# The experts' down product as three half-precision products, its weights through the staging ring

**Trace summary.** One profiled execution on the slowest core, in us unless ns is written; L12 is line 12 of the kernel. 1 busy time (PEld: TensorE's weight loads), 2 busy tenths in 40 slices (PEclk: granted clock), 3 DMA queues, 4 the chain that ended last, 5 costly groups with the idle time before them and its releaser, 6 DMA issues.

```text
span 1391.1 us, 18879 instructions
## 1 busy us (share of the span) xinstructions
PE 1147.7 (83%) x7025; PEld 631.0 (45%) x7026; DVE 573.3 (41%) x979; ACT 477.4 (34%) x811; POOL 99.9 (7%) x110
## 2 busy tenths in 40 slices
PE   4699859849999999998689999509999999999900
PEld 1255436625555556565233444304455545555400
DVE  1644243243323232324814352644634454445357
ACT  1433233142333333334002122304655464455334
POOL 0000000000000000000010001131010001010032
PEclk9799869858999999999589999759999999999965
DMA  9765110028123030108911110565997988978355
GB/s 335 283 227 183 46 46 0 9 73 290 48 55 91 12 97 9 48 18 213 262 53 47 61 60 31 161 252 189 392 340 253 346 308 278 360 263 331 113 196 184
DMA packets 127224, 228.23 MB, mean 164 GB/s; under 512 B 10339, under 2 KB 49024, under 8 KB 126999
## 3 DMA queue, kind: packets, MB, share of 16 engines
q1 hardware_dynamic: 113096, 191.83, 41.2%
q0 software_dynamic: 7168, 21.06, 4.5%
q10 hardware_dynamic: 6896, 14.45, 2.7%
HBM read 193.48 MB, written 33.85 MB: 163 GB/s over the span
## 4 chain that ended last, share of the span: by engine, by line
PE 67%; DVE 8%; DMA 4%; ACT 4%; issue 2%; SPq 2%; POOL 1%; POOLq 0%; DVEq 0%; ACTq 0%
PE banks L1879 8%; PE banks L1990 8%; PE banks L1604 4%; PE banks L1606 4%; PE banks L1605 4%; PE banks L1954 4%; PE banks L1956 4%; PE banks L1955 4%; PE banks L2000 3%; PE banks L1808 2%; PE banks L2013 2%; PE banks L1727 2%; PE banks L1856 2%; PE banks L1779 1%; DMA arena<-slot_rows,ids 1%
## 5 line engine op out<-in xcount | busy, mean ns | idle before, releaser
L1466 DVE SCALAR_TENSOR_TENSOR arena<-arena 128x2048 f16<-128x2048 f32 x64 | 143.8, 2288 | 103.7 <-ACT arena L996 103.7
L1604 PE MATMUL banks<-arena 128*128 128x384 f16 (+4 forms) x536 | 176.6, 329 | 1.4 <-DVE arena L1124 1.4
L1605 PE MATMUL banks<-arena 128*128 128x384 f16 (+4 forms) x536 | 176.2, 329 | 0.0
L1606 PE MATMUL banks<-arena 128*128 128x384 f16 (+4 forms) x536 | 176.2, 329 | 0.0
L996 ACT ACTIVATE arena<-arena 128x2048 f16<-128x2048 f32 x64 | 119.0, 1911 | 47.9 <-DMA arena<-in_moe_w_up_dram 22.3
L1879 PE MATMUL banks<-arena 128*128 128x512 f32 x256 | 118.6, 624 | 0.0
L1990 PE MATMUL banks<-arena 128*128 128x512 f32 x256 | 113.7, 597 | 0.0
L1954 PE MATMUL banks<-arena 128*128 128x512 f16 x256 | 97.9, 383 | 2.6 <-DVE arena L1494 2.6
L1955 PE MATMUL banks<-arena 128*128 128x512 f16 x256 | 97.8, 382 | 0.0
L1956 PE MATMUL banks<-arena 128*128 128x512 f16 x256 | 97.8, 382 | 0.0
L1879 PEld LDWEIGHTS banks<-arena 128*128 128x128 f32 x256 | 50.5, 200 | 62.6 <-issue 62.6
(11 more groups left out here) (342 smaller groups left out, 1623.0 us busy)
## 6 DMA issues: line engine op xcount, KB each, us to landing
arena<-in_moe_w_gate_dram SPq DMA_DIRECT2D x32, 1024.0 KB, 6.9
arena<-in_moe_w_up_dram SPq DMA_DIRECT2D x32, 1024.0 KB, 9.5
arena<-in_moe_w_down_dram SPq DMA_DIRECT2D x16, 2048.0 KB, 12.6
arena<-in_w_ada_dram SPq DMA_DIRECT2D x12, 2048.0 KB, 12.3
arena<-in_w_in_dram SPq DMA_DIRECT2D x18, 512.0 KB, 6.1
slot_rows<-arena SPq DMA_DIRECT2D x2, 4096.0 KB, 20.0
slot_rows<-arena ACTq DMA_DIRECT2D x32, 256.0 KB, 7.3
out_dram<-arena SPq DMA_DIRECT2D x15, 512.0 KB, 3.3
```

Source lines behind the costliest of these rows:

```text
L1466: v.scalar_tensor_tensor(out=w_lo[s][p // 2][:, part], in0=stage[p], scalar=WS, in1=w_hi[s][p // 2][:, part], op0=ALU.mult, op1=ALU.subtra ...
L1604: mm(out, hTh[:, k, tok], wh(k), start=(first and k == ks[0]), stop=False)
L1605: mm(out, hTh[:, k, tok], wl(k), start=False, stop=False)
L1606: done = mm(out, hTl[:, k, tok], wh(k), start=False, stop=(last and k == ks[-1]))
```

**Timings so far.**

| | us |
|---|---|
| time, median of 3 runs | 1392.66 (1388.19 to 1393.68) |
| the profiled execution's own time | 1392.78 |
| its span in the trace | 1391.1 |
| TensorE busy | 1147.7 (83%) |
| TensorE weight loads | 631.0 (45%) |
| VectorE busy | 573.3 (41%) |
| ScalarE busy | 477.4 (34%) |
| GpSimd busy | 99.9 (7%) |
| mean granted TensorE clock | 0.892 of full |

**Task.**

```python
# x: 1032 x 1024; wg, wu: 16 x 1024 x 512; wd: 16 x 512 x 1024, all float32
hid = jax.nn.silu(jnp.einsum('nd,edf->nef', x, wg)) * jnp.einsum('nd,edf->nef', x, wu)
y = jnp.einsum('nef,efd->nd', hid * gate[:, :, None], wd)
```

**Patch.** The down weights are treated as the gate and up weights: they arrive as pieces 4 and 5 of an expert, through the same four slots, which now turn over six pieces for each expert; the two 2 MB buffers are gone, and third high and low buffers take their place. ScalarE writes all six high parts. VectorE still writes the low parts of pieces 0 to 3. Those of pieces 4 and 5 are made by GpSimd in two steps: it multiplies the slot in place by 1024, waits for that, and subtracts the high part. These steps stand in GpSimd's program behind the gather of the expert's first tile and ahead of every gather that follows. The hidden rows are split too, the high part by ScalarE's copy and the low part by a new subtraction on VectorE. The down product becomes three half-precision products in place of one float32 product, and the copy of its result divides by 1024. The diff, cut to its core:

```diff
@@ -55,7 +55,8 @@
 PIECE = 2048
-PIECES = 4
+PIECES = 6
+RING = 4
 EPS = 1e-6
@@ -404,14 +405,13 @@
         m0 = A_MOE
-        w_hi, w_lo, wD = [], [], []
+        w_hi, w_lo = [], []
         for s in range(2):
             for parts in (w_hi, w_lo):
-                parts.append([V(m0 + i * PIECE, PIECE).bitcast(F16) for i in range(2)])
-                m0 += 2 * PIECE
-            wD.append(V(m0, 4 * D))
-            m0 += 4 * D
-        sg, hid, hidT = V(m0, FF), V(m0 + FF, FF), V(m0 + 2 * FF, FF)
+                parts.append([V(m0 + i * PIECE, PIECE).bitcast(F16) for i in range(3)])
+                m0 += 3 * PIECE
+        sg, hid = V(m0, FF), V(m0 + FF, FF)
+        hidTh, hidTl = (V(m0 + 2 * FF + i * FF // 2, FF // 2).bitcast(F16) for i in range(2))
         assert m0 + 3 * FF <= A_STAGE
@@ -461,7 +461,7 @@
         zero_ok = sem("zero_ok"); st_zero = sem("st_zero"); st_out = sem("st_out")
-        gi_in = sem("gi_in"); xg_in = sem("xg_in"); piece_in = [sem(f"piece_in{r}") for r in range(4)]; down_in = [sem(f"down_in{r}") for r in range(2)]
+        gi_in = sem("gi_in"); xg_in = sem("xg_in"); piece_in = [sem(f"piece_in{r}") for r in range(4)]; hidTl_ok = sem("hidTl_ok"); dlo_ok = sem("dlo_ok"); scl_ok = sem("scl_ok")
         phi_ok = sem("phi_ok"); plo_ok = sem("plo_ok")
@@ -481,7 +481,10 @@
-            eng.wait_ge(plo_ok, e * PIECES + (p + 1))
+            if p < 4:
+                eng.wait_ge(plo_ok, e * 4 + (p + 1))
+            else:
+                eng.wait_ge(dlo_ok, e * 2 + (p - 3))
@@ -619,14 +622,14 @@
-            def load_piece(e, p):
-                src = (wg_flat, wu_flat)[p // 2][bass.ds(e * D + (p % 2) * (D // 2), D // 2), :]
-                sp.dma_start(stage[p].rearrange("p (k n) -> p k n", n=FF), src.rearrange("(k p) n -> p k n", p=P))\
-                  .then_inc(piece_in[p], 16)
-
-            def load_down(e, s):
-                sp.dma_start(wD[s].rearrange("p (k n) -> p k n", n=D),
-                             wd_flat[bass.ds(e * FF, FF), :].rearrange("(k p) n -> p k n", p=P)).then_inc(down_in[s], 16)
+            def load_piece(e, q, p):
+                r = (q * PIECES + p) % RING
+                if p < 4:
+                    src = (wg_flat, wu_flat)[p // 2][bass.ds(e * D + (p % 2) * (D // 2), D // 2), :]
+                else:
+                    src = wd_flat[bass.ds(e * FF + (p - 4) * (FF // 2), FF // 2), :]
+                sp.dma_start(stage[r].rearrange("p (k n) -> p k n", n=FF if p < 4 else D), src.rearrange("(k p) n -> p k n", p=P))\
+                  .then_inc(piece_in[r], 16)
@@ -646,33 +649,33 @@
             for p in range(3):
-                load_piece(0, p)
+                load_piece(0, 0, p)
             sp.dma_start(fng, final_norm_g.rearrange("(a n) -> a n", a=1).partition_broadcast(P)).then_inc(vec_in, 16)
...
             sp.wait_ge(st_zero, 16)
-
-            load_down(0, 0)
             stage_end(sp, 4)
...
-            load_piece(0, 3)
-
-            def load_expert(e, s, wait):
+            load_piece(0, 0, 3)
+            for p in range(RING, PIECES):
+                sp.wait_ge(plo_ok, p - RING + 1)
+                load_piece(0, 0, p)
+
+            def load_expert(e, q):
                 for p in range(PIECES):
-                    low_made(sp, e - 1, p)
+                    if p < 2:
+                        low_made(sp, e - 1, p + 2)
+                    elif p < 4:
+                        low_made(sp, e - 1, p + 2)
+                    else:
+                        low_made(sp, e, p - 4)
                     sp.nop(nofuse=True)
-                    load_piece(e, p)
-                if wait:
-                    done = sp.value_load(etab[0:1, bass.ds(e - 1, 1)], min_val=1, max_val=MH - NE)
-                    sp.wait_ge(y_ps, done)
-                    sp.nop(nofuse=True)
-                load_down(e, s)
-            load_expert(1, 1, False)
-            sp.wait_ge(route_ok, 1)
+                    load_piece(e, q, p)
+            load_expert(1, 1)
             with sp.Fori(1, NE // 2) as i:
-                load_expert(i * 2, 0, True)
-                load_expert(i * 2 + 1, 1, True)
+                load_expert(i * 2, 0)
+                load_expert(i * 2 + 1, 1)
             stage_end(sp, 5)
@@ -737,12 +740,27 @@
-            with pool.Fori(0, NE) as e:
+            def split_down(e, s, p):
+                pool.wait_ge(phi_ok, e * PIECES + (p + 1))
+                pool.nop(nofuse=True)
+                part = slice((p % 2) * PIECE, (p % 2 + 1) * PIECE)
+                raw = stage[(s * PIECES + p) % RING]
+                nc.gpsimd.tensor_scalar(raw, raw, WS, None, ALU.mult).then_inc(scl_ok, 1)
+                pool.wait_ge(scl_ok, e * 2 + (p - 3))
+                pool.nop(nofuse=True)
+                nc.gpsimd.tensor_tensor(w_lo[s][2][:, part], raw, w_hi[s][2][:, part], ALU.subtract).then_inc(dlo_ok, 1)
+
+            def expert(e, s):
                 start, end = spans(pool, e)
                 gather(start, e * CAP)
+                split_down(e, s, 4)
+                split_down(e, s, 5)
                 with pool.If(end - start - 1):
...
                         gather(start + j, e * CAP + j * HR + HR)
+            with pool.Fori(0, NE // 2) as i:
+                expert(i * 2, 0)
+                expert(i * 2 + 1, 1)
             end = pool.value_load(etab[0:1, NE:NE + 1], min_val=NE, max_val=MH - NE)
@@ -990,14 +1008,15 @@
-            def split_piece(e, s, p):
-
-                act.wait_ge(piece_in[p], e * 16 + 16)
-                A(w_hi[s][p // 2][:, (p % 2) * PIECE:(p % 2 + 1) * PIECE], stage[p], ACT.Copy, scale=WS).then_inc(phi_ok, 1)
+            def split_piece(i, s, p):
+                n = s * PIECES + p
+                act.wait_ge(piece_in[n % RING], i * (32 * PIECES // RING) + (n // RING * 16 + 16))
+                A(w_hi[s][p // 2][:, (p % 2) * PIECE:(p % 2 + 1) * PIECE], stage[n % RING], ACT.Copy, scale=WS).then_inc(phi_ok, 1)
             for p in range(3):
...
             stage_end(act, 4)
-            split_piece(0, 0, 3)
+            for p in range(3, PIECES):
+                split_piece(0, 0, p)
@@ -1017,35 +1036,35 @@
                     act.wait_ge(hidT_ps, t * 2 + 4)
-                    A(hidT[:, 0:w], bank(4, w), ACT.Copy).then_inc(hidT_ok, 2)
+                    A(hidTh[:, 0:w], bank(4, w), ACT.Copy).then_inc(hidT_ok, 2)
                 else:
...
                         act.wait_ge(hidT_ps, t * 2 + (j + 3))
-                        A(hidT[:, 2 * j * P:(2 * j + 2) * P], bank(4 + 3 * j)[:, 2 * j * P:(2 * j + 2) * P], ACT.Copy).then_inc(hidT_ok, 1)
+                        A(hidTh[:, 2 * j * P:(2 * j + 2) * P], bank(4 + 3 * j)[:, 2 * j * P:(2 * j + 2) * P], ACT.Copy).then_inc(hidT_ok, 1)
                 high_rows(t + 1)
-                split(1)
-                split(2)
-                split(3)
+                for p in range(1, PIECES):
+                    split(p)
                 act.wait_ge(y_ps, t + 1)
                 act.wait_ge(yrow_out, t * 32 + 32)
-                A(yM[:, 0:2 * w], banks[:, 512 * 5:512 * 5 + 2 * w], ACT.Copy).then_inc(y_cp, 1)
+                A(yM[:, 0:2 * w], banks[:, 512 * 5:512 * 5 + 2 * w], ACT.Copy, scale=1.0 / WS).then_inc(y_cp, 1)
                 act.wait_ge(y_cp, t + 2)
...
-            def expert(e, s, last):
+            def expert(i, s, last):
+                e = i * 2 + s
                 start, end = spans(act, e)
-                tile(start, start + e, (lambda p: None) if last else (lambda p: split_piece(e + 1, 1 - s, p)), False)
+                tile(start, start + e, (lambda p: None) if last else (lambda p: split_piece(i + s, 1 - s, p)), False)
                 with act.If(end - start - 1):
...
             with act.Fori(0, NE // 2 - 1) as i:
-                expert(i * 2, 0, False)
-                expert(i * 2 + 1, 1, False)
-            expert(NE - 2, 0, False)
-            expert(NE - 1, 1, True)
+                expert(i, 0, False)
+                expert(i, 1, False)
+            expert(NE // 2 - 1, 0, False)
+            expert(NE // 2 - 1, 1, True)
             act.wait_ge(yrow_out, act.value_load(etab[0:1, NE:NE + 1], min_val=NE, max_val=MH - NE) * 32 + 32)
@@ -1463,7 +1482,7 @@
                 part = slice((p % 2) * PIECE, (p % 2 + 1) * PIECE)
-                v.scalar_tensor_tensor(out=w_lo[s][p // 2][:, part], in0=stage[p], scalar=WS,
+                v.scalar_tensor_tensor(out=w_lo[s][p // 2][:, part], in0=stage[(s * PIECES + p) % RING], scalar=WS,
                                        in1=w_hi[s][p // 2][:, part], op0=ALU.mult, op1=ALU.subtract).then_inc(plo_ok, 1)
@@ -1508,6 +1527,14 @@
                                                op1=ALU.mult).then_inc(hid_ok, 1)
+                if half:
+                    dve.wait_ge(hidT_ok, t * 2 + 2)
+                    v.tensor_tensor(hidTl[:, 0:w], bank(4, w), hidTh[:, 0:w], ALU.subtract).then_inc(hidTl_ok, 2)
+                else:
+                    for j in range(2):
```

(40 more changed lines are left out.)

**Outcome.** The edit cost 21.1% of the run time.

The changed kernel takes 1685.24 us (median of 4 runs, 1683.91 to 1688.02), the kernel before 1392.58 us beside it: ratio 1.211, 95% interval 1.208 to 1.214, some 293 us more. The direction and the place were forecast, the size was not: 1560 us was forecast, some 167 us more than before, and the time lies 65 us above the range.

The account below looks back on a forecast made before the run. A once-per-expert loop through GpSimd's low parts and the gather bounds the kernel: fifteen turns of some 35.5 us, 532 us in place of 364, plus 8, less 2, give +173 us; a little off makes 1560 us, range 1480 to 1620.

Parts of the forecast that it names:

- TensorE's saving of 37 us: Experts' down product on TensorE: three half-precision products save 1.8 us per tile, about 1.1 per half tile, 37 us in all.
- The loop: Once per expert: transposes, ScalarE's copy and high parts, GpSimd's low parts, next gather; some 35.5 us, half tile or not.
- ScalarE: ScalarE's part of the loop: copying rows, 1.0 us, and writing pieces 1 to 4, four times 1.91 us.
- Gather: Gather in the loop: 7.1 us from index load to row load, then row transfer; about 12 us in all.
- Transposes and waits: TensorE's transposes and the waits in the loop, put at 2 us a turn.
- Subtraction: GpSimd's second step for a low part, with two inputs: estimated at twice the scaling's 2.1 us.
- scaling is about 2.1 us: GpSimd's first step for a low part, sized from its 1.04 us copy of half a piece.
- GpSimd's two low parts: GpSimd's scaling and subtraction for both down-weight pieces in the loop, estimated at 12.5 us together.
- the first copy of hidden rows: Ahead of the fifteen loops: the first gather was forecast to wait some 8 us more.
- The other side: GpSimd's steps and gather fit beside TensorE's work, loop under 24 us, 37 us kept: 1356 us; chance of faster 0.04.

**Why the prediction was right in kind and too small.**

The main cause of the 293 us is GpSimd's two-step low parts of the down weights, 20.3 us for an expert, standing in its program ahead of the gather that TensorE's next transposes wait for. With those low parts moved to VectorE and nothing else changed the kernel took 1441.7 us in place of 1685.2, so 243 of the 293 us are theirs. The other 50 stay with what is left of the change: the ring of four slots for six pieces, the three-product down with its extra splits on ScalarE and VectorE, and in that run two more low parts for each expert on VectorE. Together these are slower than the kernel before and not faster.

**TensorE's saving of 37 us: not had.** The prediction took 1.8 us off each tile and 1.1 off each half tile, as three half-precision products are shorter than one in float32. It also said that this counts only if the rest keeps pace, and nothing did: TensorE waited 292.8 us for gathered rows. Even with VectorE making all low parts the kernel took 1441.7 us, 3.8% more than before. There the down product of a full tile took 5.3 us in place of 7.0, close to the forecast, but that of a half tile 4.6 in place of 3.7, at a granted clock of 0.59: the 1.1 us for each of seven half tiles was not there. Over 16 tiles and seven half tiles that is still about 20 us less, so the 50 us are not the products' own time on TensorE.

**The loop: right, and it is what makes the kernel slower.** The prediction said that transposes, ScalarE's high parts, GpSimd's low parts and the next gather form a ring of waits closed once for each expert, whether or not it has a half tile. The trace has that chain link for link, 42.6 us a turn, and the steps are alike with a half tile and without one (39 to 45 us), where they were 30.0 and 19.2 before. Replacing the multiply by a copy took 118 us of busy time off GpSimd and 121 us off the kernel.

**The terms.** ScalarE: 8.6 us forecast, 8.3 measured. Gather: 12, 11.1. Transposes and waits: 2, 2.9, as the transposes ran at a lower granted clock (0.50 over 1187.6 to 1190.5 us, 1.00 before; over all of them one took 385 ns on average, 281 before). Subtraction: twice a copy was the estimate, 4.2 us; it took 4.07.

**The step that failed is "scaling is about 2.1 us".** It was worked out from GpSimd's copy of half a piece, 1.04 us. The multiply took 5.36 us at the least, 6.07 on average; the 0.7 between them is time in which VectorE's work held it up. GpSimd's two low parts took 20.3 us where 12.5 were forecast, more than the whole excess of the turn (42.6 us, forecast 35.5). With a copy in place of the multiply the mean step of an expert was 35.0 us and the kernel took 1564.4, near the 1560 forecast, so the rest of the sum was sized well. That 1560 and 16 times 7.9 us for the multiplies add up to 1687, against 1685.2 measured, is partly luck: the turn grew by 7.1 us and not by 7.9, while the first copy of hidden rows came 20.9 us later where 8 were forecast, and the terms as stated add up to 35.1, not 35.5. The failure was to price one operation by another on the same engine, and then to give a range (1480 to 1620) that left that term hardly any room.
**Order or amount.** Moving the gather ahead of the low parts gave 17 us (1668.1 us). The chain then held only GpSimd's work and its transfers. So the loop is not merely a matter of order: low parts and gathers in series on one engine are 36 to 38 us for most experts without a half tile, which took 19.2 us before.

**A second loop that the prediction did not name.** Four slots now turn over six pieces. Piece 5 can't load before the low part of piece 1 is made, about 5 us after the transposes; the load takes another 5, its high part waits on ScalarE, and the down result and the next silu stand behind it. It is hidden while GpSimd is slow. It showed when the multiply was left out altogether: 59 us less work on GpSimd than with the copy gave only 24 us. It is also in the chain of the kernel with all low parts on VectorE (1441.7 us). Two reorderings of ScalarE's program, the result copy ahead of pieces 4 and 5, and the silu ahead of the next piece 0, were expected to bring back 40 to 80 us and gave 8 in all, the second next to nothing (1433.6 and 1433.4 us). With both, experts without a half tile were back at 19.2 us, but those with one took 35 to 37 (before 30.0). That the loads of the ring hold the experts is read from the chains and not shown by a run that changes the ring alone. In the last of these kernels VectorE's low parts are 14% of the chain beside 28% for the loads, so VectorE's two added low parts are a rival that stands untested. How much of the 50 us goes with more slots, and whether TensorE's saving could then be had, stays open.

**The other side.** The strongest way to a faster kernel was that GpSimd's steps fit beside TensorE's work, at 1356 us. They miss that by far: 20.3 us of low parts and 11.1 of gather are 31.4, more than the 24.3 us of an expert even before ScalarE is counted.

**What to carry to other kernels.**

Before work goes to an engine that looks idle, find what already stands in its program and who waits for that: here GpSimd was busy for 7% of the time, but every tile's transposes wait for its gather. Price an operation only by a row of the same operation (here the copy took 1.9 us and the multiply 5.4), and an unpriced term in a closed loop counts once for each turn, so it belongs in the range. When more pieces pass through the same slots, follow each piece from the release of its slot to its first reader, and see what stands behind that reader in its engine's program.

**What the runs showed of the hardware.**

On GpSimd, 2048 float32 elements in each of 128 partitions took 1.88 us to copy in place, 4.05 us to subtract a half-precision operand, and 5.36 us to multiply by a constant in place: one input took longer than two. These are times with VectorE out of the way. Why the multiply is so slow was not tested.

VectorE and GpSimd held each other up. In the changed kernel VectorE's low part of a piece, 2.29 us alone, took 4.04 us when it began under GpSimd's subtraction that ran from 1172.55 to 1176.62; it ended 2.15 us after that one did. The other way round, the first multiply of a turn (1156.33, 6.40 us) began while VectorE's low parts were still running; they ended at 1157.50, 1.17 us later, and the multiply took 1.04 us more than its 5.36:

```profile
1150.80 6.70 DVE L1485 SCALAR_TENSOR_TENSOR arena<-arena 128x2048 f16<-128x2048 f32 x3 [0.57 <-ACT arena L1014]
1174.73 4.04 DVE L1485 SCALAR_TENSOR_TENSOR arena<-arena 128x2048 f16<-128x2048 f32 x1 [8.01 <-ACT arena L1014]
```

The same shows in other turns. With VectorE's low part ending 2.06 us behind its start a multiply took 7.29 us, and the first copy of a turn took 2.96 us in place of 1.89. In the run with the gather ahead, where VectorE was idle at that point, the first multiply behind a gather took 5.38. The Trainium skill, Trainium Architecture — The Big Picture, section "What this means for kernel authors", says that the port pair the two engines share is "an exclusive lock (not a bandwidth split)"; these times agree with that. One case does not fit a lock held for all of an operation: a low part of VectorE that began 0.91 us into a multiply (1039.21, 5.36 us) ended 0.41 us after it, so the two ran beside each other in part.

TensorE's granted clock fell from 1.00 through the experts (960 to 1300 us) to 0.77 on average (960 to 1600 us), a mix of its two levels, 1.2 and 2.4 GHz, with 17 idle stretches of 17 us on average ahead of the transposes (the 292.8 us above). It cost about 1 us a turn, in the transposes (2.9 us where they took 1.9 before); the other matmuls were off the chain.
